# A layer norm scaled at the eviction of its transposes, its residual scaled inside two later products

**Trace summary.** One profiled execution on the slowest core, in us unless ns is written; L12 is line 12 of the kernel. 1 busy time (PEld: TensorE's weight loads), 2 busy tenths in 40 slices (PEclk: granted clock), 3 DMA queues, 4 the chain that ended last, 5 costly groups with the idle time before them and its releaser, 6 DMA issues.

```text
span 1337.7 us, 23124 instructions
## 1 busy us (share of the span) xinstructions
PE 1292.6 (97%) x9233; PEld 1064.6 (80%) x9233; DVE 686.0 (51%) x909; ACT 508.1 (38%) x878; POOL 579.4 (43%) x356
## 2 busy tenths in 40 slices
PE   7999999999999998999999999999999999999996
PEld 6888788888888885487777888888888888888885
DVE  2486831112244468845478788867651111344447
ACT  4363232223332223234354677766232233322230
POOL 4344344444444452135454456636064444444440
PEclk9999999999999998999999999997999999999998
DMA  7233253332554331274443122103343333323311
GB/s 272 76 95 125 61 143 95 94 94 78 152 143 114 94 95 48 100 268 155 152 150 105 35 60 71 34 19 111 95 136 100 95 98 105 95 95 94 96 61 63
DMA packets 113580, 139.54 MB, mean 104 GB/s; under 512 B 10416, under 2 KB 86240, under 8 KB 113504
## 3 DMA queue, kind: packets, MB, share of 16 engines
q1 hardware_dynamic: 108896, 121.67, 30.1%
q10 hardware_dynamic: 4608, 16.78, 3.4%
HBM read 123.76 MB, written 14.68 MB: 103 GB/s over the span
## 4 chain that ended last, share of the span: by engine, by line
PE 81%; DVE 14%; ACT 3%; issue 2%; DMA 0%; SPq 0%; ACTq 0%; DVEq 0%
PE bank L1703 37%; PE bank L1798 9%; PE bank L1800 9%; PE bank L1799 9%; PE bank L2010 2%; DVE a_lo L1174 2%; DVE x_tok L1204 2%; DVE x_tok L1206 2%; DVE stats L1193 2%; PE bank L1893 2%; DVE x_tok L1226 1%; PE bank L2058 1%; PE bank L2111 1%; PE bank L2174 1%; PE bank L2108 1%
## 5 line engine op out<-in xcount | busy, mean ns | idle before, releaser
L483 POOL TENSOR_TENSOR w_lo<-raw,w_hi 128x1024 fp32r<-128x1024 f32 x176 | 432.7, 2464 | 611.4 <-ACT w_hi L684 560.9
L684 ACT ACTIVATE w_hi<-raw 128x1024 fp32r<-128x1024 f32 x176 | 184.2, 1056 | 281.7 <-PE bank L1703 274.6
L1703 PE MATMUL bank<-w_hi,a_hi 128*128 128x512 f32 x756 | 235.6, 393 | 5.3 <-DVE a_lo L1174 5.3
L1798 PE MATMUL bank<-xT_hi,w_hi 128*128 128x512 f32 (+1 forms) x640 | 236.3, 369 | 3.9 <-POOL w_lo L483 3.9
L1799 PE MATMUL bank<-xT_lo,w_hi 128*128 128x512 f32 (+1 forms) x640 | 235.4, 368 | 0.0
L1800 PE MATMUL bank<-xT_hi,w_lo 128*128 128x512 f32 (+1 forms) x640 | 235.4, 368 | 0.0
L1703 PE MATMUL bank<-w_hi,a_lo 128*128 128x512 f32 x756 | 233.4, 390 | 0.0
L1703 PE MATMUL bank<-w_lo,a_hi 128*128 128x512 f32 x756 | 233.2, 390 | 0.0
L1174 DVE TENSOR_TENSOR a_lo<-big,a_hi 128x512 fp32r<-128x512 f32 x64 | 141.3, 2212 | 178.8 <-ACT a_hi L703 175.7
L1291 DVE TENSOR_TENSOR big<-relu 128x512 f32 (+1 forms) x64 | 45.8, 716 | 274.1 <-ACT relu L809 274.1
L1703 PEld LDWEIGHTS bank<-w_hi,a_hi 128*128 128x128 f32 x756 | 140.8, 188 | 39.7 <-issue 11.1
(11 more groups left out here) (304 smaller groups left out, 1651.8 us busy)
## 6 DMA issues: line engine op xcount, KB each, us to landing
raw<-in_ffn_w SPq DMA_DIRECT2D x128, 512.0 KB, 3.9
raw<-in_rw_w_rkv SPq DMA_DIRECT2D x24, 512.0 KB, 4.1
raw<-in_gm_w_in SPq DMA_DIRECT2D x16, 512.0 KB, 4.1
early<-proj SPq DMA_DIRECT2D x8, 1024.0 KB, 6.0
proj<-stage ACTq DMA_DIRECT2D x14, 512.0 KB, 3.5
proj<-low_stage ACTq DMA_DIRECT2D x10, 512.0 KB, 5.1
raw<-in_gm_w_out SPq DMA_DIRECT2D x8, 512.0 KB, 3.6
raw<-in_rw_w_o SPq DMA_DIRECT2D x8, 512.0 KB, 3.9
```

Source lines behind the costliest of these rows:

```text
L483: nc.gpsimd.tensor_tensor(w_lo[:, j, :], raw[:, j, :], w_hi[:, j, :].bitcast(F32), ALU.subtract).then_inc(w_lo_ready, 1)
L684: nc.scalar.activation(w_hi[:, j, :], raw[:, j, :], ACT.Copy).then_inc(w_hi_ready, 1)
L1703: last = nc.tensor.matmul(bank[2 * t + h][:], a[:, j, tok], w[:, h * HALF:(h + 1) * HALF], start=start and m == 0, stop=stop and m == 2)
L1798: nc.tensor.matmul(dst, w_hi[:, j, col], xT_hi[:, k, tokens], start=k == 0, stop=False)
```

**Starting point.**

| what | value |
|---|---|
| time, median of 3 | 1344.61 us (1338.95 to 1346.42) |
| the profiled execution | 1339.47 us, span 1337.7 us |
| busy PE (TensorE matmul) | 1292.6 us, 97% |
| busy DVE (VectorE) | 686.0 us, 51% |
| busy ACT (ScalarE) | 508.1 us, 38% |
| busy POOL (GpSimd) | 579.4 us, 43% |
| chain that ended last, by engine | PE 81%, DVE 14%, ACT 3%, issue 2% |

**Computes.**

```python
h = _layer_norm(ALPHA * h + mix, ln1_g[0], ln1_b[0], LN_EPS)
f = jnp.square(jax.nn.relu(h @ ffn_w1[0])) @ ffn_w2[0]
h = _layer_norm(ALPHA * h + f, ln2_g[0], ln2_b[0], LN_EPS)     # the norm of the change
# layer 1, RWKV-7
xx = _token_shift(x) - x
xr, xw, xk, xv, xa, xg = (x + xx * mu[i] for i in range(6))
r = xr @ w_rkv[0]
k = xk @ w_rkv[1]
v = xv @ w_rkv[2]
w_log = -jax.nn.softplus(-(w0 + jnp.tanh(xw @ w1) @ w2)) - 0.5
a = jax.nn.sigmoid(a0 + (xa @ a1) @ a2)
g = jax.nn.sigmoid(xg @ g1) @ g2
```

**Modification.** The norm of `down0` ends, on VectorE, at (y - mean) * rstd, one tensor_scalar operation for each half of a tile (`residual_stats`); gain and shift are taken when the transposes are evicted to `xT`, where channels lie on partitions, in operations of 128x128 on ScalarE (VectorE for the last tile's second half). The gain and shift by channel come with the rows of `mu`, which are transposed once. `x_tok` gets gain and shift in eight VectorE operations of 128x1024 (`scale_residual`), one after each of slabs 2 to 5 in `key` (tiles 0 and 1) and in `receptance` (tiles 2 and 3). Tile 2 is transposed within tile 3's products, not behind them; the first token shifts wait for both halves of the last tile. The gains of the group norm, which share a buffer with those of this norm, are loaded later, ahead of the state stage's first loads.

```diff
@@ -254,8 +254,9 @@
         gate_shift = sb("gate_shift", [P, HALF], at=place["k_gain"])
         DONE = (TT - 1) * P
         gn = sb("gn", [P, 2, D], at=place["gains"])
-        mu = sb("mu", [P, 6, KT])
-        mu_rows = sb("mu_rows", [6 * KT, P])
+        mu = sb("mu", [P, 8, KT])
+        mu_rows = sb("mu_rows", [8 * KT, P])
+        GAIN, SHIFT = 6, 7
         halves = sb("halves", [P, 2])
         select = sb("select", [P, BASE])
         decays = sb("decays", [P, 3, PAIRS, 2])
@@ -388,6 +390,10 @@
                                     sp.dma_start(x_tok[:, t, :], x[0, t * P:(t + 1) * P, :]).then_inc(x_in[t], 16)
                             if (name, i, j) == ("rw_out", 0, 1):
 
+                                sp.wait_ge(x_ready, 2 * TT)
+                                for g, vector in enumerate((rw_gn_g, rw_gn_b)):
+                                    sp.dma_start(gn[:, g, :], vector.partition_broadcast(P).rearrange("p a n -> p (a n)")
+                                                 ).then_inc(gn_in, 16)
                                 for z in range(2):
                                     sp.wait_ge(stage_out[z], 16 * 2 * TT // 2)
                                 for b in range(8):
@@ -414,7 +420,10 @@
                             load(name, source, i, j)
                         if (name, i) == ("v", 0):
                             sp.dma_start(ws_in[:], gm_ws[0].rearrange("g t s -> t g s")).then_inc(ws_arrived, 16)
-                            sp.dma_start(mu_rows[:], rw_mu[0].rearrange("m (k p) -> (m k) p", p=P)).then_inc(mu_in, 16)
+                            sp.dma_start(mu_rows[0:6 * KT, :], rw_mu[0].rearrange("m (k p) -> (m k) p", p=P)).then_inc(mu_in, 16)
+                            for m, vector in ((GAIN, ln2_g), (SHIFT, ln2_b)):
+                                sp.dma_start(mu_rows[m * KT:(m + 1) * KT, :], vector[0].rearrange("(k p) -> k p", p=P)
+                                             ).then_inc(mu_in, 16)
                             sp.dma_start(bs_all[:], gm_bs.partition_broadcast(P).rearrange("p a g t -> p (a g) t")
                                          ).then_inc(bs_arrived, 16)
                             for half, vector in enumerate((gm_vn_g, gm_vn_b)):
@@ -426,10 +435,6 @@
                             for half, vector in ((W_ROWS, rw_w0), (A_ROWS, rw_a0)):
                                 sp.dma_start(bias[half, :], vector.partition_broadcast(LORA).rearrange("p a n -> p (a n)")
                                              ).then_inc(bias_in, 16)
-                            sp.wait_ge(x_ready, 2 * TT)
-                            for g, vector in enumerate((rw_gn_g, rw_gn_b)):
-                                sp.dma_start(gn[:, g, :], vector.partition_broadcast(P).rearrange("p a n -> p (a n)")
-                                             ).then_inc(gn_in, 16)
                         if (name, i) == ("receptance", 0):
 
                             sp.wait_ge(slab_used, first_slab["key"] + 1)
@@ -733,6 +738,17 @@
                     nc.scalar.activation(dst, bank[b][:].rearrange("p (k t) -> p k t", t=P), ACT.Copy
                                          ).then_inc(xT_ready, 1)
 
+            def turned_scaled(t):
+
+                for h in range(1 if t == TT - 1 else 2):
+                    act.wait_ge(x_turned, 2 * 2 * TT + 2 * t + h + 1)
+                    for k in range(4):
+                        last = nc.scalar.activation(xT[:, 4 * h + k, PAD + t * P:PAD + (t + 1) * P],
+                                                    bank[2 * t + h][:, k * P:(k + 1) * P], ACT.Identity,
+                                                    bias=mu[:, SHIFT, 4 * h + k:4 * h + k + 1],
+                                                    scale=mu[:, GAIN, 4 * h + k:4 * h + k + 1])
+                    last.then_inc(xT_ready, 1)
+
             def std_of(norm, t):
                 act.wait_ge(var_ready, norm * TT + t + 1)
                 nc.scalar.activation(std[:], mean_var[:, 1:2], ACT.Sqrt).then_inc(std_ready, 1)
@@ -822,7 +838,14 @@
 
             load_gains(2, ln2_g[0:1], ln2_b[0:1])
             mlp(0)
-            finish_norm("down0", FT, 2, 2)
+            std_of(2, 0)
+            std_of(2, 1)
+            turned_scaled(0)
+            std_of(2, 2)
+            turned_scaled(1)
+            turned_scaled(2)
+            std_of(2, 3)
+            turned_scaled(3)
 
 
             for j in range(SLOTS):
@@ -1235,6 +1258,52 @@
                     for t in range(2, TT):
                         low_x(t, times)
 
+            def residual_stats(name, which):
+
+
+                product = row_products.index(name)
+                dve.wait_ge(gains_in, 32 * (which + 2))
+                for t in range(TT):
+                    for h in range(2):
+                        if (t, h) == (0, 0):
+                            dve.wait_ge(tile_summed, product * (TT - 1) + 1)
+                        elif h == 0:
+                            dve.wait_ge(half_summed, normed.index(name) * (TT - 1) + t)
+                        elif t < TT - 1:
+                            dve.wait_ge(tile_summed, product * (TT - 1) + t + 1)
+                        else:
+                            dve.wait_ge(slab_used, first_slab[name] + COUNT[name])
+                        y = x_tok[:, t, h * HALF:(h + 1) * HALF]
+                        then(nc.vector.scalar_tensor_tensor(y, y, ALPHA, bank[2 * t + h][:], ALU.mult, ALU.add))
+                        last = done.inc(nc.vector.bn_stats(stats[:, h, :], y))
+                    dve.wait_ge(dve_done, last)
+                    then(nc.vector.bn_aggr(mean_var[:], stats[:].rearrange("p h s -> p (h s)")))
+                    nc.vector.tensor_scalar(mean_var[:, 1:2], mean_var[:, 1:2], LN_EPS, None, ALU.add
+                                            ).then_inc(var_ready, 1)
+                    dve.wait_ge(std_ready, (which + 1) * TT + t + 1)
+                    then(nc.vector.reciprocal(rstd[:], std[:]))
+                    for h in range(2):
+                        y = x_tok[:, t, h * HALF:(h + 1) * HALF]
+                        nc.vector.tensor_scalar(y, y, mean_var[:, 0:1], rstd[:, 0:1], ALU.subtract, ALU.mult
+                                                ).then_inc(z_ready, 1)
+                t = TT - 1
+                dve.wait_ge(x_turned, 2 * 2 * TT + 2 * TT)
+                for k in range(4):
+                    last = nc.vector.tensor_scalar(xT[:, 4 + k, PAD + t * P:PAD + (t + 1) * P],
+                                                   bank[2 * t + 1][:, k * P:(k + 1) * P], mu[:, GAIN, 4 + k:4 + k + 1],
+                                                   mu[:, SHIFT, 4 + k:4 + k + 1], ALU.mult, ALU.add)
+                last.then_inc(xT_ready, 1)
+
+            def scale_residual(m):
+                t = m // 2
+                dve.wait_ge(x_turned, 3 * 2 * TT)
+                if m % 2 == 0:
+                    dve.wait_ge(z_ready, 2 * t + 2)
+                    done.inc(nc.vector.tensor_tensor(x_tok[:, t, :], x_tok[:, t, :], gains[:, 0, :], ALU.mult))
+                else:
+                    dve.wait_ge(dve_done, done.n)
+                    nc.vector.tensor_tensor(x_tok[:, t, :], x_tok[:, t, :], gains[:, 1, :], ALU.add).then_inc(x_ready, 1)
+
             def low_x(t, times):
 
                 for h in range(2):
@@ -1326,10 +1395,10 @@
                     dve.wait_ge(wa_split, j)
                     nc.vector.tensor_tensor(lo[:], raw2[:], hi[:].bitcast(F32), ALU.subtract).then_inc(wa_split, 1)
             mlp(0, KT)
-            residual_norm("down0", 1, 2, False)
-
-
             dve.wait_ge(mu_ready, 1)
+            residual_stats("down0", 1)
+
+
             R_MIX, W_MIX, K_MIX, V_MIX, A_MIX, G_MIX = range(6)
 
             def mix_into(dst, k, m):
@@ -1337,7 +1406,7 @@
                                                       ALU.mult, ALU.add)
             for k in range(KT):
 
-                dve.wait_ge(xT_ready, 3 * 2 * TT - (1 if k < KT // 2 else 0))
+                dve.wait_ge(xT_ready, 3 * 2 * TT)
                 then(nc.vector.tensor_tensor(xxT[:, k, :], xT[:, k, PAD - 1:PAD - 1 + S], xT[:, k, PAD:],
                                              ALU.subtract))
                 if k >= 2:
@@ -1391,6 +1460,8 @@
                     low_of(k // SLOTS, k % SLOTS, m0, lambda k: mix[:, k % SLOTS, :])
                     if k + 2 < KT:
                         mix_slab(k + 2)
+                    if u < 2 and 2 <= k < 6:
+                        scale_residual(4 * u + k - 2)
                     if u == 0 and k == 1:
                         drain_g(2)
                         drain_g(3)
@@ -1772,6 +1843,8 @@
                                     last.then_inc(slab_used, 1)
                                 if turning is not None and t >= 2 and (h, j) == (0, 1):
                                     turn_x(turning, t - 2)
+                                if turning == 1 and (t, h, j) == (TT - 1, 1, 1):
```

(18 more changed lines are left out.)

**After the run.** The kernel needs nearly the same time, 0.5% more.

The changed kernel took 1346.41 us in the median of 20 executions, the kernel before 1339.26 us: a ratio of 1.005, 95% interval 1.0035 to 1.0066, or some 6.7 us slower (the medians are 7.15 us apart). The executions of the changed kernel are spread wider (1342.4 to 1357.6 us, leaving out one at 1693.77 us with a mean granted clock of 0.713; before 1337.9 to 1346.4) and follow TensorE's mean granted clock: at 0.988 four of them took 1342.4, 1342.6, 1342.73 and 1346.51, at 0.977 one took 1357.6. The kernel before does the same: of 36 executions of it that were timed beside the experiments and have their clock on record, the nine at 0.988 took 1338.62 us in the median. Against these the changed kernel is slower by 4.0 us at 0.988 and by 3.4 to 4.2 at 0.984 to 0.987, with one to three executions of it at each.

A forecast was written before the change was run, and what follows sets the result against it. With TensorE as the bottleneck in key and receptance, 1 us gained at the norm against 5.5 us lost in the two products made 4.5 us slower; predicted 1349.0 us, range 1340 to 1355.

The forecast's parts named there:

- the passes after slabs 2 and 3: In key and receptance: VectorE operations of 128x1024, 1.3 us each, said to fit into waits.
- those after 4 and 5: In key and receptance: no wait there for the added VectorE operations; TensorE loses some 2.9 us net in each product.
- the recorded sum: Loss of TensorE over key and receptance together, some 2.9 us net and as much again, written as 5.5 us.
- VectorE's mix of slab 7: Late in key: it falls under GpSimd's subtraction at 591.44, beside which a mix took 2.88 us.
- slab 6 some 3 us late: Late in key: slab 6 is ready at about 596 us instead of 593.
- The gain of the norm: End of the first down projection: one pass per half instead of two, less added transpose and eviction costs; net about 1 us.
- The late load of the group norm's gains: Just ahead of the state stage's first load: it may add a microsecond.
- The sum of 4.5 us: Whole kernel: minus 1 us at the norm plus 5.5 us in key and receptance, 4.5 us slower.
- within 0.5% of before: Whole kernel: outcome given a chance of 0.64, beside slower at 0.27 and faster at 0.09.

**Why the prediction was right, and where its steps were off.**

The main cause: the gain and shift of the residual, taken out of the norm, came back as eight VectorE passes of 128x1024 (1.21 us each) among the subtractions that make the low parts of the left operands of the products `key` and `receptance`. Those after slabs 4 and 5 (a slab is 128 of the 1024 channels summed over) have no slack there. Each product became 2.1 us longer (44.79 to 46.88 us and 45.08 to 47.17). With the eight passes alone, in the kernel before, the products took 46.94 and 47.25 us and the kernel 1344.53 us, a ratio of 1.0035; with the whole change, but the passes put between the products, 44.77 and 45.06 us and 1339.13 us, a ratio of 1.0001. Of the 6.7 us, 4.2 are these, less some 0.2 that the norm gained; the rest goes with a clock of TensorE that is lower with the passes there, and how they lower it is open.

- Direction and place were right: the prediction had the passes after slabs 2 and 3 free and those after 4 and 5 on TensorE's path. The size was 2.1 us a product, not 2.9. (Twice 2.9 is 5.8; the recorded sum has 5.5.) The step that was off is the one that had VectorE's mix of slab 7 stretched to 2.88 us beside GpSimd's subtraction of the low weights, and slab 6 some 3 us late. VectorE went through without being held, and slab 6 came about 1.1 us late, by the distance from `key`'s start; GpSimd was the one that waited, its subtraction took 5.14 us in place of 2.40, and slab 7 came 2.1 us late.
- The page "SBUF — State Buffer" of the Trainium skill, section "SBUF: two separate sides", says that VectorE and GpSimd share a port pair as an exclusive lock when a VectorE instruction has two operands there, and that whoever starts first keeps it for the whole instruction. The traces agree on the lock: in the rows shown, GpSimd's subtraction and VectorE's two-operand instructions make no headway together, and with statistics, one operand, in place of the passes the subtraction took 2.86 us. On who goes first the starts on record differ from the page: the subtraction, shown from 590.25, gave way to a pass shown from 590.74.
- Why a pass cost what it did: from slab 4's subtraction on, VectorE's subtractions and GpSimd's follow one another, and TensorE waits for the last. A pass puts most of its 1.2 us into that row, whoever is held: with the pass after slab 5 gone from its place the products took 45.81 and 46.08 us, half of the loss; with statistics of about the same length as the passes the wait moved from GpSimd to VectorE, and `receptance` still took 46.84 us.
- The gain of the norm, put at 1 us, was too large: from `down0`'s last slab to the first token shift the new norm takes 27.02 us against 27.26 where TensorE is at half speed, and 26.16 against 26.80 where the transposes run at full speed, so 0.24 to 0.6 us. The norm's own pass did shrink, and the last tile's transposes began 1.8 us earlier, by the distance from `down0`'s last slab (23.61 against 25.41 us). But from their start to the first shift it is 3.41 us, not 1.85: the shift waits for all eight transposes, not four, and behind them for VectorE's own eviction of the second half in four pieces, 1.36 us, which ends at 522.91, just ahead of the shift at 522.95. ScalarE's four pieces were done at 522.20.
- The late load of the group norm's gains, put at up to a microsecond, cost nothing that can be seen: from `value`'s first matmul to the state stage's first 30.33 us against 30.30; with the load late and the passes between the products, from there to the end 649.2 against 649.3.
- What no term of the sum had: TensorE's clock. At a mean granted clock of 0.988 the changed kernel took 1342.67 us in the median of four, the kernel before 1338.62 in nine: 4.0 us, close to 4.2 less the norm's part. The rest, 2.6 us of the 6.7, is the clock's by an estimate: its mean is 0.9848 over the changed kernel's executions (without the one at 0.713) and 0.9867 over 36 of the kernel before, 0.0019 lower, so twice that share of 1345 us, 5.1 us, more at half speed, of which half, 2.6 us, is lost. The 36 were timed beside the experiments, not beside the changed kernel, so the split is rough. In the two traces compared it shows as a half-speed stretch of 23.9 us in place of 13.7 late in the state stage.
- Work left between the slabs goes with the lower clock, the other parts of the change do not. With the passes between the products, and new norm and late load in, ten of eleven executions took 1337.0 to 1340.3 us, and one had a mean clock of 0.985 or less, as one of 18 of the kernel before beside them. With four passes in `key` alone it was five of six; with three passes a product six of nine, and with the statistics nine of ten, where the kernel before beside these two had six of 18; with the eight passes alone, in the kernel before, only one of five. Why the clock falls is open. A wait of 1.82 us inside `key` had half speed behind it for some 3.5 us, the equal wait inside `receptance` had none. Nor does it follow from how late the state stage comes alone: a VectorE instruction some 6 us ahead of the stretch (899.62 before) came 3.9 and 4.0 us later in the two traces with 23.9 us at half speed (the changed kernel, the eight passes alone), but 3.7 us later with four passes in `key` and 9.1 us later with the statistics, where the stretch was 13.7 us as before. The traces of all four experiments that left work between the slabs also show some 3.5 us at half speed between 719 and 730 us; those of the kernel before, of the changed kernel and of the one with the passes between the products do not.
- That 1349.0 us came so near is in part luck. It was 4.4 us over a median of three executions of 1344.61; over 20 executions the kernel before takes 1339.26 us, 5.35 less. The sum of 4.5 us is to be held against 6.7 measured: the passes were 1.3 us too dear in it and the norm's gain 0.4 to 0.8 us too large, and the clock was missing. The measured ratio, 1.005, lies on the bound of "within 0.5% of before", to which the prediction gave 0.64, against 0.27 for slower.

**What to carry to other kernels.**

Work that is moved off a critical stretch needs a place where its engine is idle, not one where its share of busy time is low: here 15 us of idle VectorE lay between the products, and four passes put there cost nothing that shows, while four passes between slabs cost 2.1 us. Where VectorE's two-operand instructions and GpSimd alternate, add their times as if they were one engine (a pass of 1.21 us cost 1.0 to 1.1 us here), and look for what TensorE waits for last; the wait may be put down to "issue". And new waits of TensorE may come with a lower clock, and then cost more than their length: compare the granted clock of many executions, not of one.

**What the runs showed of the hardware.**

- In the changed kernel GpSimd's subtraction, once begun at 590.25, was passed by three VectorE instructions that started after it (at 590.74 and, twice, from 591.88), and finished 2.2 us after the last of them ended. An instruction's start in the trace is not yet the start of its work.
- The clock fell to half speed for some 3.5 us behind one wait of 1.82 us inside a product, in the run with statistics in place of the passes; behind an equal wait in the next product, in the same execution, it stayed at full speed.
- ScalarE's eviction of 128x512 took 0.60 us in one piece, a plain copy, and 1.50 us in four of 128x128 with scale and shift; VectorE's four took 1.36 us.
